# Four modulation loads issued among the input loads, and the first four experts' rows picked straight into columns

**Profiler page.** The page is one execution under the profiler, slowest core; times in us unless marked ns, Lnnn a source line. Parts: engine busy times, 40 slices in busy tenths (PEclk is TensorE's granted clock), DMA queues, the critical chain, the costliest instruction groups (busy, mean ns, idle before and its releaser), DMA issues.

```text
span 2488.5 us, 36036 instructions
## 1 busy us (share of the span) xinstructions
PE 2092.6 (84%) x16276; PEld 1499.5 (60%) x16276; DVE 907.6 (36%) x1311; ACT 740.8 (30%) x1130; POOL 94.5 (4%) x136
## 2 busy tenths in 40 slices
PE   5998886666668776666669999989999999999999
PEld 3764542222224522222239989968988988978997
DVE  4654520000002410000035347556445444445543
ACT  4433210000001200000034446346445444355542
POOL 2100000000000000000001100000100100000110
PEclk8999898888888888888889999989999999999999
DMA  7369899999998699999995444306555555535552
GB/s 288 135 245 410 328 383 428 426 428 427 427 422 341 252 428 427 427 428 427 427 376 170 170 145 153 112 27 203 170 203 178 187 189 184 194 135 177 170 177 95
DMA packets 181593, 679.28 MB, mean 273 GB/s; under 512 B 7952, under 2 KB 101296, under 8 KB 150976
## 3 DMA queue, kind: packets, MB, share of 16 engines
q1 hardware_dynamic: 178224, 667.12, 68.3%
q0 software_dynamic: 2496, 7.24, 0.8%
q10 hardware_dynamic: 720, 2.62, 0.3%
HBM read 675.90 MB, written 1.05 MB: 272 GB/s over the span
## 4 chain that ended last, share of the span: by engine, by line
PE 57%; DMA 34%; DVE 5%; ACT 2%; SPq 1%; issue 1%; DVEq 0%; ACTq 0%
PE ps L253 46%; DMA ring<-in_w_exp_gate 14%; DMA ring<-in_w_exp_down 8%; DMA ring<-in_w_exp_up 8%; DMA ring<-in_w_mod 4%; PE ps L1858 3%; PE ps L2690 2%; DVE ring_r L666 1%; PE ps L772 1%; PE ps L1873 1%; PE ps L605 1%; PE ps L606 1%; DMA w_group<-in_w_pool_grp 1%; PE ps L611 1%; PE ps L596 1%
## 5 line engine op out<-in xcount | busy, mean ns | idle before, releaser
L253 PE MATMUL ps<-HH,ring_r 128*128 128x256 f32 x2720 | 538.8, 282 | 2.7 <-DVE ret_V L3516 2.2
L253 PEld LDWEIGHTS ps<-HH,ring_r 128*128 128x128 f32 x2720 | 436.6, 189 | 6.5 <-DVE ret_V L3516 2.7
L1858 PE MATMUL ps<-ring,XS 128*32 128x256 f32 x4096 | 295.3, 440 | 148.9 <-DMA ring<-in_w_exp_gate 108.6
L666 DVE TENSOR_TENSOR ring_r<-ring,ring_r 128x2048 fp32r<-128x2048 f32 (+2 forms) x150 | 320.8, 2178 | 190.2 <-ACT ring_r L657 190.1
L1858 PEld LDWEIGHTS ps<-ring,XS 128*32 128x32 f32 x4096 | 138.8, 123 | 332.1 <-DMA ring<-in_w_exp_gate 162.1
L253 PE MATMUL ps<-HL,ring_r 128*128 128x256 f32 x1136 | 319.6, 281 | 0.0
L657 ACT ACTIVATE ring_r<-ring 128x2048 fp32r<-128x2048 f32 (+2 forms) x152 | 269.2, 1821 | 94.2 <-PE ps L253 74.7
L1873 PE MATMUL ps<-ring,AT 128*32 128x512 f32 x960 | 155.4, 781 | 134.4 <-DMA ring<-in_w_exp_down 128.9
L2097 ACT ACTIVATE SG<-ps 128x256 f32<-128x256 f32 x32 | 12.3, 384 | 804.3 <-PE ps L1858 789.6
L253 PEld LDWEIGHTS ps<-HL,ring_r 128*128 128x128 f32 x1136 | 214.8, 189 | 0.4 <-issue 0.2
L1975 DVE TENSOR_TENSOR AA<-SG,ps 128x256 f32<-128x256 f32 x32 | 13.5, 421 | 511.6 <-PE ps L1858 511.6
(11 more groups left out here) (572 smaller groups left out, 2803.2 us busy)
## 6 DMA issues: line engine op xcount, KB each, us to landing
ring<-in_w_exp_gate SPq DMA_DIRECT2D x64, 2048.0 KB, 41.6
ring<-in_w_exp_up SPq DMA_DIRECT2D x64, 2048.0 KB, 40.7
ring<-in_w_exp_down SPq DMA_DIRECT2D x64, 2048.0 KB, 40.7
ring<-in_ffn_wgu SPq DMA_DIRECT2D x88, 1024.0 KB, 7.7
ring<-in_w_mod SPq DMA_DIRECT2D x24, 2048.0 KB, 12.4
ring<-in_ffn_wd SPq DMA_DIRECT2D x20, 2048.0 KB, 7.8
ring<-in_odd_w_in SPq DMA_DIRECT2D x12, 2048.0 KB, 7.8
ring<-in_even_w_in SPq DMA_DIRECT2D x6, 2048.0 KB, 8.5
```

What stands on the lines that cost most here:

```text
L253: ins = e.matmul(out, l, r, start=start and i == 0, stop=stop and i == n - 1, skip_group_check=True)
L666: v.tensor_tensor(lo[:, c], s[:, c], hi[:, c].bitcast(F32), ALU.subtract).then_inc(*E.up("split_dve", name, q))
L1858: ins = e.matmul(self.GU[which][32 * j:32 * j + 32, :], self.XS[:, 4 * hk + k, 32 * n:32 * n + 32], W[:, k, 256 * j:256 * j + 256], start= ...
```

**Timings so far.**

- time, median of 3 (lowest to highest): 2490.58 us (2490.28 to 2492.7)
- the profiled execution's own time, its span: 2490.33 us, 2488.5 us
- TensorE busy, share of the span: 2092.6 us, 84%
- VectorE, ScalarE: 907.6 us, 740.8 us
- DMA share, GB/s, 62 to 124 us (input products): 0.38, 136
- DMA share, GB/s, 187 to 249 us (lanes and attention): 1.00, 410
- DMA share, GB/s, 311 to 800 us (experts of block 0, then the pool mixer): 0.99, 417
- DMA share, GB/s, 800 to 871 us (routing of block 1): 0.55, 222
- TensorE busy, 1306 to 2488 us (second network): 1160.55 of 1182 us

**Task.**

```python
m_lat = silu(c) @ w_mod[i] + b_mod[i]            # six rows of 1024: shift, scale, gate, twice
h = modulate(x, g_norm1[0], m[0], m[1])          # rmsnorm(x) * g * (1 + scale) + shift
y, _ = even_mixer(h, hc, ...)                    # GQA attention beside a two-way chunked mLSTM
x = x + m[2] * y                                 # block 1: pool_mixer instead
h = modulate(x, g_norm2[i], m[3], m[4])
aff = softmax(h @ w_router[i])
gate, idx = top_k(aff.T, 32)                     # each of 16 experts takes 32 tokens
xs = h[idx]
a = silu(xs @ w_gate[e]) * (xs @ w_up[e])
x = x + m[5] * scatter_add((a @ w_down[e]) * gate)
...                                              # second network: RWKV, retention, four SwiGLU layers
```

**Change tried.** Modulation group 1 gets a place of its own (number 9, over tiles written later) and is loaded between the input loads; its products stand between the input products. The 16 other loads go through five places. In the mixture, `PN` is made for the first four experts first, their rows are picked straight into columns (row tile as the stationary operand, `PN` as the moving one), and the subtractions that make `XL` stand earlier. Places 7 and 8 no longer overlap tiles of the mixer's end, and the order of the expert places is another.

```diff
-        self.R = Ring([ring[:, i, :] for i in range(6)] + [self.M.at(f"ring{i}", self.M.n - i * SLOT, (SLOT,)) for i in (2, 1, 3)], self.E)
+        self.R = Ring([ring[:, i, :] for i in range(6)] +
+                      [self.M.at(f"ring{n}", at, (SLOT,)) for n, at in ((6, self.M.n - 2 * SLOT), (7, self.M.n - SLOT), (8, self.extra))], self.E)
...
     def rest(self):
-        return self.loads[4:]
+        return self.loads[8:]
     def spread(self, program):
-        for _ in range(8):
-            yield
-            for _ in range(3):
-                next(program, None)
+        for n in range(8):
+            yield
+            for step in range(3):
+                if step != 1 or n % 2 == 0:
+                    next(program, None)
                 yield
...
 class Even:
+    EARLY = (9,)
+    REST = (1, 2, 4, 0, 5)
+    EARLY_AT = (4, 6, 1)
...
-        self.tmp = M.at("ev_tmp", at2, (2, 512))
+        self.tmp = self.QK[:, 4:6, :]
...
+        early = {768: (0,), 512: (1, 2), 0: (3,)}
         for c0, n in self.columns():
             sp_columns(S, sp, w, self.SLOTS, ("in", c0), S.I["w_in_even"][0], c0, n)
-        self.mod.sp_rest(sp, w, self.SLOTS)
+            for kp in early.get(c0, ()):
+                self.mod.sp_block(sp, w, self.EARLY, 1, kp)
+        for at, (n, kp) in enumerate(self.mod.rest()):
+            if at == 2:
+                w.wait_ge(E.at("used", ("in", 1792)))
+            if at == 4:
+                w.wait_ge(E.at("even_pe", "o", 3))
+            self.mod.sp_block(sp, w, self.REST, n, kp)
...
+                if j in self.EARLY_AT:
+                    self.mod.pe_products(e, w, 1, self.EARLY_AT.index(j), (7,))
...
+                if what == "kv" and t == 1:
+                    self.mod.pe_products(e, w, 1, 3, (7,))
+                if what == "kv" and t == 3:
+                    w.wait_ge(E.at("mod_dve", "row", 1))
+                    self.mod.pe_sums(e, 1)
...
 class Moe:
-    SLOTS = (0, 3, 4, 5, 1, 2, 6, 7, 8), (4, 5, 1, 2, 6, 7, 0, 3, 8)
+    SLOTS = (4, 5, 1, 3, 7, 8, 2, 0, 6), (4, 5, 1, 2, 6, 7, 0, 3, 8)
...
-        for hf in range(2):
-            ps, free = B.take((0, 1), ("rows", i, hf), (("moe_act", "moe_dve")[hf], "rows", i))
-            w.wait_ge(*(E.at(*f) for f in free), E.at("moe_dve", "pick", i, 0), E.at("moe_dve", "xl", i, 1))
-            mm(e, ps, [(self.PN[:, t, 0:128], x[:, t, 512 * hf:512 * hf + 512]) for t in range(2) for x in (self.XH, self.XL)]).then_inc(
-                *E.up("moe_pe", "rows", i, hf))
         for u in range(2):
             ps, free = B.take((2, 3), ("first", i, u), (("moe_act", "moe_dve")[u], "first", i))
-            w.wait_ge(*(E.at(*f) for f in free), E.at("moe_act", "rows", i), E.at("moe_dve", "rows", i))
+            w.wait_ge(*(E.at(*f) for f in free), E.at("moe_dve", "pick", i, 0), E.at("moe_dve", "xl", i, 1, 1))
             for q in range(4):
-                ins = e.transpose(ps[:, 128 * q:128 * q + 128], every8(self.GX, 4 * u + q), S.ident)
+                ins = mm(e, ps[:, 128 * q:128 * q + 128], self.picked(4 * u + q, slice(0, 128)))
             ins.then_inc(*E.up("moe_pe", "first", i, u))
...
+    def picked(self, k, c):
+        return [(every8(x, k), self.PN[:, t, c]) for t in range(2) for x in (self.XH[t], self.XL[:, t, :])]
...
         self.dve_tokens(v, w, i)
+        self.dve_low(v, w, i, 1, 1, slice(512, 1024))
+        self.dve_pick(v, w, i, 0)
+        self.dve_diagonal(v, w, i, 1)
         self.dve_repeat(v, w, i, "index", self.IF)
         self.dve_repeat(v, w, i, "value", self.VL)
-        for t in range(2):
-            self.dve_low(v, w, i, t)
```

More of the change, by code:

```diff
@@ L309, in __init__ @@
         self.M = Memory(nc, base + 4 * 6 * SLOT, 53200 - 6 * SLOT)
-        self.extra = self.M.n - 3 * SLOT
-        self.R = Ring([ring[:, i, :] for i in range(6)] + [self.M.at(f"ring{i}", self.M.n - i * SLOT, (SLOT,)) for i in (2, 1, 3)], self.E)
+        self.extra = self.M.n - 3 * SLOT - 152
+        self.R = Ring([ring[:, i, :] for i in range(6)] +
+                      [self.M.at(f"ring{n}", at, (SLOT,)) for n, at in ((6, self.M.n - 2 * SLOT), (7, self.M.n - SLOT), (8, self.extra))], self.E)
         self.ps = ctx.enter_context(nc.psum_tensor("ps", [128, 8, 512], F32))
@@ L327, in __init__ @@
         self.router = [M.take(f"router{i}", 8, 16) for i in range(2)]
+        M.top = -(-M.top // 8) * 8
+        self.at_gate = M.top
         self.gate = M.take("gate", 2, D)
@@ L859, in rest @@
     def rest(self):
-        return self.loads[4:]
+        return self.loads[8:]
     def spread(self, program):
-        for _ in range(8):
+        for n in range(8):
             yield
-            for _ in range(3):
-                next(program, None)
+            for step in range(3):
+                if step != 1 or n % 2 == 0:
+                    next(program, None)
                 yield
-    def sp_rest(self, sp, w, ids):
-        for n, kp in self.rest():
-            self.sp_block(sp, w, ids, n, kp)
     def pe_rest(self, e, w):
@@ L958, in __init__ @@
         self.QK = M.take("QK", 8, 512)
+        S.R.tiles.append(M.at("ring_early", M.top, (SLOT,)))
         self.V1 = M.take("V1", 4, 4, 129)
@@ L972, in __init__ @@
         self.HT = self.QK
+        M.top = at1 + 4096 + 232
         at2 = M.top
@@ L987, in __init__ @@
         self.mx, self.sm = M.take("mx", 8), M.take("sm", 8)
-        self.MT, self.HO = M.at("MT", at1, (8, 256)), M.at("HO", at1 + 2048, (2, 2, 512))
+        self.MT, self.HO = M.at("MT", at1 + 232, (8, 256)), M.at("HO", at1 + 232 + 2048, (2, 2, 512))
+        assert at1 + 232 >= S.extra + SLOT and at2 <= M.n - SLOT + 152
         self.HM = self.QK[:, 0:4, 0:256]
-        self.tmp = M.at("ev_tmp", at2, (2, 512))
+        self.tmp = self.QK[:, 4:6, :]
         self.T1, self.T2 = S.gate[:, 0, :], S.gate[:, 1, :]
@@ L1019, in sp @@
         self.mod.sp_block(sp, w, (5,), 0, 3)
+        early = {768: (0,), 512: (1, 2), 0: (3,)}
         for c0, n in self.columns():
             sp_columns(S, sp, w, self.SLOTS, ("in", c0), S.I["w_in_even"][0], c0, n)
-        self.mod.sp_rest(sp, w, self.SLOTS)
+            for kp in early.get(c0, ()):
[6 more added lines that the diff above has]
+            self.mod.sp_block(sp, w, self.REST, n, kp)
         for half in range(2):
-            sp_columns(S, sp, w, (1 + half,), ("out", half), S.I["w_out_even"][0], half * 512, 512)
+            sp_columns(S, sp, w, ((2, 0)[half],), ("out", half), S.I["w_out_even"][0], half * 512, 512)
     def pe(self, e, w):
@@ L1063, in pe @@
                     *E.up("even_pe", "qk", j))
-            E.alias("even_pe", "used", name)
+                if q == 3:
+                    E.alias("even_pe", "used", name)
+                if j in self.EARLY_AT:
+                    self.mod.pe_products(e, w, 1, self.EARLY_AT.index(j), (7,))
         in_turn(self.pe_rows(e, w), self.pe_gates(e, w), after_steps(8, self.pe_turned(e, w)))
@@ L1321, in dve_rows @@
                     v.tensor_copy(self.VA[:, t, :], ps[:, 128:256]).then_inc(*E.up("even_dve", "kv", t))
+                    if t == 2:
+                        self.mod.dve_row(v, w, 1)
+                    if t == 3:
+                        self.mod.dve_column(v, w, 1)
                 yield
@@ L1576, in act_rows @@
                 if what == "q":
+                    w.wait_ge(E.at("used", ("mod", 1, 3)))
                     a.activation(self.QA[:, t - 2, :], ps, ACT.Copy).then_inc(*E.up("even_act", "q", t))
@@ L1715, in pool @@
             g.tensor_scalar(self.QK[:, j, :], self.QK[:, j, :], 128.0 ** -0.5, None, ALU.mult).then_inc(*E.up("even_pool", "k", j))
-        g.memset(self.V1[:, :, :, 128:129], 1.0).then_inc(*E.up("even_pool", "one"))
         w.wait_ge(E.at("even_dve", "conv", 3))
@@ L1720, in pool @@
         g.memset(self.LF, 0.0).then_inc(*E.up("even_pool", "zero"))
+        w.wait_ge(E.at("used", ("mod", 1, 3)))
+        g.memset(self.V1[:, :, :, 128:129], 1.0).then_inc(*E.up("even_pool", "one"))
         rope = self.rope[:, 0, :, :].unsqueeze(2)
@@ L1750, in __init__ @@
         self.HT = M.take("moe_HT", 8, 256)
-        self.XL, self.XH = M.at("XL", at_x, (2, D), F32R), M.at("XH", at_h, (2, D), F32R)
+        self.XL = M.at("XL", at_x, (2, D), F32R)
+        self.XH = [M.at("XH_0", S.at_gate, (D,), F32R), M.at("XH_1", at_h, (D,), F32R)]
         self.GR = M.at("GR", at_x, (16, 256))
-        self.GX = S.gate[:, 0, :]
         self.at_small = M.top
@@ L1783, in sp @@
             for which, name, hk in self.halves_of(n):
-                if i == 0 and n == 0 and which == 0 and hk == 1:
+                if i == 0 and n == 0 and which == 1 and hk == 1:
                     w.wait_ge(E.at("lane_pe", "num", 7), E.at("att_pe", "o", 7))
-                if i == 0 and n == 1 and which == 0 and hk == 0:
+                if i == 0 and n == 1 and which == 1 and hk == 0:
                     w.wait_ge(E.at("even_dve", "x", 1, 1))
```

(68 more changed lines are left out.)

**Outcome.** Change in run time: -0.59%.

The kernel takes 2477.13 us (median of 5, 2476.54 to 2478.82) against 2490.28 us before (median of 5, 2488.61 to 2492.7): a ratio of 0.9941, 95% interval 0.993 to 0.9952. The forecast was 2474 us, range 2465 to 2484.

What follows compares the result with a forecast made beforehand. The prediction took the loop of scan lanes and attention as the stage that matters, with DMA full and TensorE waiting on modulation loads. Mixer 13 us and routing 4 us: 2490.6 - 13 - 4 = 2473.6 us; predicted 2474, range 2465 to 2484.

Steps and rivals of the forecast that it cites:

- four loads in the loop stood in TensorE's way: Loop of scan lanes and attention, about 155 to 255 us: TensorE loses 14.1 us to modulation loads; four of twenty leave.
- the mixer would end 13 us earlier: End of the mixer: about 13 us earlier, net of moving four modulation loads out of the loop.
- The cost side: Input stage: the four loads' products enter a stage where TensorE has few gaps, counted at 6 us.
- The gain side: Loop: four loads out take 4 x 4.9 = 19.7 us of transfer and 4 x 1.97 = 7.9 us of products.
- the move alone does it: Loop: the mixer's 13 us was derived from taking four of twenty loads out; no gain counted for more places.
- the shift passes to the end: First expert product, 317.48 us: expert places full before it, DMA runs full after, so its shift passes to the end.
- the moved expert places bring nothing alone: Expert loads: moving their places gains nothing alone, since those loads had landed before they were used.
- each routing gains 2 us: Routing in each of the two mixtures: gain 2 us from the earlier subtraction, set against the new picks.
- the 2.27 us subtraction would leave the path: Routing: the 2.27 us subtraction leaves the path before either mixture.
- The 7 to 9 us forecast for the 32 picks: Routing: 32 products of 128 columns take 7 to 9 us, replacing 7.3 us of picking products, copy and transposes.
- The path to the other side: Input stage stalls on its single place, loop latencies hold, half-clock picks take 14 us: about 2500 us; slower 0.03.

**Why the prediction was right, and by how much it was off.**

The kernel got 13.15 us faster (2490.28 to 2477.13), mainly because the loop of lanes, attention and modulation products stopped waiting for its loads, 14.1 us in all: the mixer ends 9.45 us earlier (292.92 to 283.47 us in the traces). The routings of the two blocks are 1.50 and 0.78 us shorter. With 0.5 us between them, which is not told from chance, that makes up the 12.3 us by which the span fell.

**That four loads in the loop stood in TensorE's way: right.** TensorE waited 14.1 us there for modulation loads, and none is left in the list of its longest waits. With all twenty loads put back into the loop, the five places and the new routing kept, 10.4 us of these waits came back and the kernel took 2482.28 us, on a chip where the kernel before took 2494.72 us. With the whole change but for the earlier loading of the first expert's down weights it took 2478.55 us there.

**That the mixer would end 13 us earlier: too much by 3.5 us, the larger of two terms that were mis-sized.** The cost side was good: 6 us were allowed for the four loads' products in the input stage, and the loop starts 6.60 us later. The gain side took all of 4 x 4.9 = 19.7 us of transfer as time (less 6 us that is 13.7, put at 13; the 7.9 us of products taken out of the loop stand in no sum), as if the transfers still paced the loop when four of them were gone. They do not. The loop shrank by 16.05 us: TensorE had 8.45 us less work and 7.60 us less idle time. Its 14.1 us of load waits went, but 5.3 us of waits for VectorE's lane operand and 1.6 us for modulation rows came up from under them. The gain could have been bounded beforehand: 14.1 us of waits and 7.9 us of products are 22.0 us at most, and whatever the next limit takes has to come off.

**That the move alone does it: only in part, and the prediction left out the other part.** The change also gives the sixteen remaining loads five places instead of three. With the four loads moved but three places kept, the mixer ends at 286.09 us, 6.83 us earlier than before the change, and the kernel took 2480.47 us. With the five places but nothing moved early it ends at 288.24 us, 4.68 us earlier. Both together give 9.45 us, less than the 11.51 us of the two alone. That this is an overlap of the two gains is not shown: 1.93 us of what the places gave alone is TensorE's work, the same 873 instructions in 92.60 instead of 94.53 us at a granted clock of 1.00 instead of 0.98. What is shown is the order of size: the move leaves 2.7 of the 14.1 us of load waits, and the places then give 2.62 us.

**That the shift passes to the end: right.** Before the first expert product the transfers stand still with their places full (DMA share 0.00 from 300 to 309 us after the change), and they run full afterwards. In the kernel before, where the prediction read this, it held only just: the transfers ran full until about 315.6 us (share 1.02 from 312 to 315 us, 0.21 from 315 to 318), under 2 us ahead of that product at 317.48. From block 1's first expert product to the end it is 1644.5 us before and 1644.4 us after.

**That the moved expert places bring nothing alone: right as far as tested.** With the two loads into places 7 and 8 held until the mixer's end again, the first expert product starts at 306.65 us instead of 306.53 us; the transfers merely fill the stretch in which they stood still. The new order of the places was not tested alone.

**That each routing gains 2 us: too much; 1.50 us in block 0 and 0.78 us in block 1, together 2.3 us of the 4 forecast.** From the mixer's end to the first expert product it was 24.56 us and is 23.06 us in block 0, and 23.83 and 23.05 us in block 1. That the 2.27 us subtraction would leave the path was right: up to the pick, the step that takes the first four experts' rows, the routing gained 2.13 and 1.67 us. The 7 to 9 us forecast for the 32 picks held, 7.93 us, against 7.30 and 7.04 us for the old pick, so 0.63 and 0.89 us were lost there; the prediction's own middle, 8 us against 7.3, would have given 1.6 us a routing and not 2. With the old pick put back under the new order the routing is 22.03 and 22.16 us: what was put earlier (the subtraction and the first experts' indices) gains 2.5 and 1.7 us, and the pick into columns gives back 1.0 and 0.9 us of it. So one part of the change works against the others.

**The path to the other side did not come about.** The input stage paid 6.60 us, less than the four loads' products take there (the 16 products of one load took 1.92 us), and the picks at half the clock took 7.93 us, not 14. Both mis-sized terms erred to the same side, so no error hid another: 17 us were forecast and 13.15 us came.

**What to carry to other kernels.**

A stretch in which DMA share and an engine's load waits are both high can be sped up by taking loads out of it, but count the gain at the waiting engine: its waits plus the work moved away, less what next holds it. The DMA share shows nothing of this: it was 0.99 in the loop before and after, since later loads fill what is freed (the first load of the experts went out at 226.7 us instead of 249.6). When two parts of a change go at the same waits, ask what the larger leaves to the other: here moving the loads left 2.7 of 14.1 us of waits, and more places could give little more than that. And when marks of single traces are compared, look at the granted clock of the stretch: the same loop ended 1.67 us apart in two traces.

**What the runs showed of the hardware.**

The 32 picks of 128 columns take 7.93 us at a granted clock of 0.50 (1.2 GHz), and the 32 of 384 columns take 8.04 us at 1.00 (2.4 GHz), in the kernel after, block 1 (first and second line):

```profile
823.85:831.78 7.93, 7.93 (x36) 7.81 (x40) 0.67 (x3) 2.79 (x5) 0.00 (x0) 0.50 0.03 12
841.62:849.66 8.04, 8.04 (x36) 7.86 (x40) 3.17 (x7) 2.69 (x4) 0.00 (x0) 1.00 1.01 427
```

If the moving columns and the clock set that time, the first would take two thirds of the second; it takes as long. In both the weight loads fill the stretch (7.81 and 7.86 us), and in the groups of instructions each of them lasts as long:

```profile
L253 PEld LDWEIGHTS ps<-PN,XH x64: 312/337/345, 298.6 to 848.8; 128*128 128x128 f32 x64
L253 PEld LDWEIGHTS ps<-PN,XL x64: 334/338/344, 298.8 to 849.1; 128*128 128x128 f32 x64
```

(Minimum, median and maximum in ns.) At half the clock that is what another 128x128 load took too: the old pick's loads of `PN`, with neighbouring columns, lasted 330 ns in the kernel before, at a granted clock of 0.50 and 0.56 in the two blocks. At the full clock it is not: the 128x128 loads of the input products, which take neighbouring columns, last 188 ns on average in the kernel after, at 1.00 from 100 to 160 us. What makes the picks' loads long at the full clock is open. Their stationary operand takes every eighth float32 of a row, but that step alone is not the reason: the transposes of `X` take the same step at a granted clock of 1.00, and their loads last 192 ns. First the loads of `PN` in the kernel before, then those of the transposes in the kernel after:

```profile
L253 PEld LDWEIGHTS ps<-XL,PN x8: 330/334/338, 310.3 to 839.7; 128*128 128x128 f32 x8
L1848 PEld LDWEIGHTS ps<-base,X x32: 185/192/208, 281.4 to 809.5; 128*128 128x128 f32 x32
```

The Trainium skill's page "TensorE: Matmul & The Clock Gate", section "LDWEIGHTS (loading the stationary operand)", gives the columns divided by 1.2 in ns; an estimate from that page is 107 ns for 128. The loads here last 188 to 338 ns, so the measurements decide. The Trainium skill's page "SBUF — State Buffer", section "Door 1: The DMA port swizzle (why `[64,N]` ≈ `[32,N]`)", says that each access that crosses to a new 16-byte line pays. Every eighth float32 lies 32 bytes on, so by it the picks' and the transposes' loads would both be long; the picks' 337 ns agree with that and the transposes' 192 ns do not, so the measurements decide here too.
